# One set of turned rows for two projections, with the norm vectors multiplied into the weights

## The edit

The rows are normalized without a vector (multiplied by the reciprocal root alone), turned once at the boundary, and used by both projections. The vectors arrive as columns, one number for each input channel, and are multiplied into the weights: by ScalarE as the scale of its copy to the high part, in eight pieces of 128x256; by VectorE within its subtraction for the low part; by GpSimd in place, before its subtraction. The second normalization, the second turns and their splits are gone, and the queries' first chunk runs on all 512 tokens in one pass.

```diff
+        def gained(w, k, g):
+            c = {"kv_norm": 0, "b_pre": K}[g] + k
+            return w[:, k * SLICE:(k + 1) * SLICE], mod[:, c:c + 1]
+
+        def gained_low(eng, s, k, g):
+            (src, gain), high = gained(raw[s], k, g), WH[s][:, k * SLICE:(k + 1) * SLICE]
+            return eng.scalar_tensor_tensor(WL[s][:, k * SLICE:(k + 1) * SLICE], src, gain, high.bitcast(F32), ALU.mult, ALU.subtract)
...
+            def pool_gained(s, ks, g):
+                for k in ks:
+                    src, gain = gained(raw[s], k, g)
+                    ins = nc.gpsimd.tensor_scalar(src, src, gain, None, ALU.mult)
+                ins.then_inc(pool_scaled, 1)
+                gained_parts[0] += 1
+                pool.wait_ge(pool_scaled, gained_parts[0])
+                for k in ks:
+                    piece = slice(k * SLICE, (k + 1) * SLICE)
+                    ins = nc.gpsimd.tensor_tensor(WL[s][:, piece], raw[s][:, piece], WH[s][:, piece].bitcast(F32), ALU.subtract)
+                return ins
...
+                    if name == "kv":
+                        ins = pool_gained(0, range(SHARED_AT // SLICE), "kv_norm")
...
+                    if name == "kv":
+                        ins = pool_gained(1, range(h // SLICE, K), "kv_norm")
...
                 if name == "q":
-                    low(0, 0)
-                    low(0, 1)
-                    low(1, 0)
-                    low(1, 1)
+                    pool.wait_ge(w_high[0], B.split[0] + 1)
+                    pool_gained(0, range(K // 2, K), "b_pre").then_inc(z_pool, 1)
+                    pool.wait_ge(z_pool, 8)
+                    pool.wait_ge(z_dve, 8)
+                    pool.sem_inc(w_split[0], 1)
+                    pool.sem_inc(raw_free[0], 1)
+                    for c in range(1, 4):
+                        n, s = B.split[c % 2] + c // 2 + 1, c % 2
+                        pool.wait_ge(w_high[s], n)
+                        pool_gained(s, range(K), "b_pre").then_inc(w_split[s], 1)
...
+            def gained_high(name, i, s, g):
...
+                for k in range(K):
+                    src, gain = gained(raw[s], k, g)
+                    ins = nact(WH[s][:, k * SLICE:(k + 1) * SLICE], src, ACT.Copy, scale=gain)
+                ins.then_inc(w_high[s], 1)
...
-            split_high("kv", 1, 0)
-            high_tile(TR["q"], 0, 4)
-            high_tile(TR["q"], 1, 6)
+            gained_high("q", 0, 0, "b_pre")
             act.wait_ge(used[1], end_use("kv", 1))
             nact(q2raw[:, :, :], PS[:, 2:4, :], ACT.Copy).then_inc(k2_step, 1)
-            split_high("kv", 1, 1)
-            for t in (2, 3):
-                high_tile(TR["q"], t, 2 * t)
+            gained_high("q", 0, 1, "b_pre")
...
+                if q == TR["dn0"]:
+                    v.tensor_scalar(hats[t % 2][:, :], x[:, t, :], stat[:, t, 5:6], None, ALU.mult).then_inc(xhat_ready, 1)
+                    return
...
-            turn_queries(0)
-            turn_queries(1)
             keys(slice(S // 2, S)).then_inc(used[1], 1)
-            turn_queries(2)
-            turn_queries(3)
...
-            queries(0, 0, 2 * K, slice(0, S // 2))
-            pe.wait_ge(h_ready, T * TR["q"] + 4)
-            queries(0, 0, K, slice(S // 2, S))
-            queries(0, K, 2 * K, slice(S // 2, S))
+            queries(0, 0, K)
+            queries(0, K, 2 * K)
```

More of the change, by code:

```diff
@@ L412, in program @@
         K2_RAW, K2_TURN, K2_ROT = 1, 2, 3
-        out_done, y_squared = sem("out_done"), sem("y_squared")
+        out_done, y_squared, pool_scaled = sem("out_done"), sem("y_squared"), sem("pool_scaled")
         PF, n = {}, CREDIT
@@ L418, in program @@
         SG = {"zu": 0}
-        TR = {"eout": 1, "oout": 2, "aout": 3, "dn0": 4, "q": 5, "wo": 6}
+        TR = {"eout": 1, "oout": 2, "aout": 3, "dn0": 4, "wo": 5}
         class Seven:
@@ L641, in ffn @@
                         load(gu, i, s, two_tiles(s, w_gu, i * 256 + s * P, i * 256 + (s * P + D_FF)))
+                sp.wait_ge(h_ready, (4 + 2 * layer) * T)
+                sp.dma_start(gains[:, 0, :], a["f_post"][layer:layer + 1, :].broadcast_to((P, D))).then_inc(gains_in, 16)
                 if layer == 0:
[L643 to L649, removed]
+                    sp.dma_start(mod[:, 0:2 * K], a["gain_cols"]).then_inc(gains_in, 16)
                 for s in range(2):
@@ L654, in ffn @@
                         load(dn, i, s, deep(s, w_dn, i * 4 + (s * 2 - 2)))
-                if layer == 0:
-                    sp.wait_ge(prod_ready, GATED[gu] + F_TILES)
-                    sp.dma_start(gains[:, 2, :], a["b_pre"].broadcast_to((P, D))).then_inc(gains_in, 16)
                 with sp.Fori(3, 6) as i:
@@ L669, in _ @@
                     load("q", i, s, cols(s, w_in["b_w_q"], i * 512 + s * 256))
-            sp.wait_ge(h_ready, 6 * T)
+            sp.wait_ge(h_ready, 5 * T)
             for j, src in ((0, a["b_post"]), (1, a["f_pre"][1:2, :])):
@@ L702, in seven_pool @@
                 pool.wait_ge(h_ready, T * v.q + 2)
-                pool.wait_ge(xhat_ready, T * {"cub": 0, "gu0": 1, "gu1": 4}[v.name] + T)
+                pool.wait_ge(xhat_ready, T * {"cub": 0, "gu0": 1, "gu1": 3}[v.name] + T)
                 for dst, k in ((v.a["a11"], 0), (v.a["a12"], K // 2)):
@@ L732, in seven_pool @@
                         chunk(i, s)
+            gained_parts = [0]
+            def pool_gained(s, ks, g):
[9 more added lines that the diff above has]
+                return ins
             for name, pairs, _ in RING:
@@ L764, in _ @@
                         piece = slice(c, c + SLICE)
+                        if name == "kv":
+                            break
                         ins = nc.gpsimd.tensor_tensor(WL[0][:, piece], raw[0][:, piece], WH[0][:, piece].bitcast(F32), ALU.subtract)
+                    if name == "kv":
+                        ins = pool_gained(0, range(SHARED_AT // SLICE), "kv_norm")
                     ins.then_inc(pool_half, 1)
@@ L772, in _ @@
                     h = SHARED_HALF
-                    nc.gpsimd.tensor_tensor(WL[1][:, h:], raw[1][:, h:], WH[1][:, h:].bitcast(F32), ALU.subtract).then_inc(pool_half, 1)
+                    if name == "kv":
+                        ins = pool_gained(1, range(h // SLICE, K), "kv_norm")
+                    else:
+                        ins = nc.gpsimd.tensor_tensor(WL[1][:, h:], raw[1][:, h:], WH[1][:, h:].bitcast(F32), ALU.subtract)
+                    ins.then_inc(pool_half, 1)
                     pool.wait_ge(pool_half, LAT_POOL + 2 * SHARED.index(name) + 3)
@@ L815, in _ @@
                 if name == "q":
-                    low(0, 0)
-                    low(0, 1)
-                    low(1, 0)
-                    low(1, 1)
+                    pool.wait_ge(w_high[0], B.split[0] + 1)
[8 more added lines that the diff above has]
+                        pool_gained(s, range(K), "b_pre").then_inc(w_split[s], 1)
+                        pool.wait_ge(w_split[s], n)
+                        pool.sem_inc(raw_free[s], 1)
                     continue
@@ L853, in split_high @@
                 nact(WH[s][:, 0:n], raw[s][:, 0:n], ACT.Copy).then_inc(w_high[s], 1)
+            def gained_high(name, i, s, g):
+                B = BASE[name]
+                act.wait_ge(w_full[s], B.full[s] + (i + 1) * (16 * B.dmas[s]))
+                act.wait_ge(used[s], B.use[s] + i)
+                act.wait_ge(gains_in, 112)
+                for k in range(K):
+                    src, gain = gained(raw[s], k, g)
+                    ins = nact(WH[s][:, k * SLICE:(k + 1) * SLICE], src, ACT.Copy, scale=gain)
+                ins.then_inc(w_high[s], 1)
             act.dma_start(small[:, :], a["k_small"]).then_inc(small_in, 16)
@@ L1169, in square_last, with next_high @@
                     nact(stat[:, t, 1:2], stat[:, t, 0:1], ACT.Sqrt, bias=stat[:, t, 4:5], scale=1.0 / D).then_inc(sqrt_ready, 1)
+                def next_high(s):
+                    if name == "dn0":
+                        gained_high("kv", 0, s, "kv_norm")
+                    else:
+                        split_high(name, pairs, s)
                 highs() if highs else highs_of(name)
@@ L1182, in boundary @@
                 square_x(T * b + 2, 1)
-                split_high(name, pairs, 0)
+                next_high(0)
                 high_tile(q, 0, 0)
@@ L1187, in boundary @@
                 square_y(3)
-                split_high(name, pairs, 1)
+                next_high(1)
                 square_x(T * b + 3, 2)
@@ L1368, in _ @@
             raw_queries(0)
-            split_high("q", 1, 0)
+            gained_high("q", 1, 0, "b_pre")
             weigh2(0)
@@ L1379, in _ @@
                     high_out(g - 1)
-                if b == 1 and g + 1 < KVH:
-                    split_high("q", (g + 1) // 2 + 1, (g + 1) % 2)
+                if b == 1 and g == 0:
+                    gained_high("q", 1, 1, "b_pre")
+                elif b == 1 and g + 1 < KVH:
```

(38 more changed lines are left out.)

## The computation

```python
def rmsnorm(x, g):
    xf = x.astype(jnp.float32)
    r = lax.rsqrt(jnp.mean(xf * xf, axis=-1, keepdims=True) + EPS)
    return (xf * r).astype(x.dtype) * g

kv = rmsnorm(h, kv_norm) @ w_kv                 # 1024 x 512
k_sh, v_sh = jnp.split(kv, 2, axis=-1)
k_sh = partial_rotary(k_sh.reshape(bsz, s, N_KV_HEADS, HEAD_DIM), cos, sin)
q = (rmsnorm(h, b_pre_norm[j]) @ b_w_q[j])      # 1024 x 1024
q = partial_rotary(q.reshape(bsz, s, N_HEADS, HEAD_DIM), cos, sin)
attn = sliding_window_sink_attention(q, k_sh, v_sh, b_sinks[j]) @ b_w_o[j]
```

## Where the time went without the edit

| what | value |
|---|---|
| median of 3 runs | 1785.66 us (1784.97 to 1785.77) |
| span of the profiled execution | 1782.4 us |
| TensorE (PE) busy | 1748.6 us, 98% |
| VectorE (DVE) busy | 1131.5 us, 63% |
| ScalarE (ACT) busy | 829.1 us, 47% |
| GpSimd (POOL) busy | 697.0 us, 39% |
| mean granted TensorE clock | 0.999 |

### Its profile

How to read it: one execution, slowest core, us unless ns; L and a number is a source line. 1 busy time by engine, 2 the same in 40 slices (tenths; PEclk the granted TensorE clock), 3 DMA queues, 4 the chain that set the end, 5 groups by cost and what they waited for, 6 DMA issues and landing times.

```text
span 1782.4 us, 29616 instructions
## 1 busy us (share of the span) xinstructions
PE 1748.6 (98%) x10548; PEld 1530.9 (86%) x10548; DVE 1131.5 (63%) x1943; ACT 829.1 (47%) x1406; POOL 697.0 (39%) x842
## 2 busy tenths in 40 slices
PE   8999999999999999999999999999998999999998
PEld 7888888877888788899899999888965899999887
DVE  7677764676667645898487777313667387877312
ACT  4323321566565543545365555324547455555322
POOL 0000036221011251765366666453323266666461
PEclk9999999999999999999999999999999999999999
DMA  9435654212112143234324333322311124343321
GB/s 370 165 132 152 196 196 181 88 39 73 43 53 62 48 154 95 72 105 132 95 72 118 95 111 113 136 100 76 131 48 48 48 76 114 96 116 94 130 95 71
DMA packets 195431, 193.20 MB, mean 108 GB/s; under 512 B 10898, under 2 KB 167314, under 8 KB 195347
## 3 DMA queue, kind: packets, MB, share of 16 engines
q1 hardware_dynamic: 194914, 191.67, 34.0%
q10 hardware_dynamic: 432, 0.42, 0.1%
HBM read 189.96 MB, written 2.10 MB: 108 GB/s over the span
## 4 chain that ended last, share of the span: by engine, by line
PE 70%; issue 13%; POOL 6%; DVE 6%; ACT 3%; DMA 0%; POOLq 0%; ACTq 0%; DVEq 0%; SPq 0%
PE PS L2267 23%; PE PS L2269 22%; PE PS L2268 22%; POOL slot_low L724 2%; POOL w_low L755 2%; POOL w_low L741 1%; ACT w_high L853 1%; PE PS L2374 1%; POOL gate_sum_a L708 1%; POOL h_sum_low L714 1%; DVE masked L2209 1%; PE PS L2902 0%; PE PS L2890 0%; ACT o_high L1071 0%; DVE x L1679 0%
## 5 line engine op out<-in xcount | busy, mean ns | idle before, releaser
L741 POOL TENSOR_TENSOR w_low<-w_raw,w_high 128x256 fp32r<-128x256 f32 x333 | 274.1, 858 | 568.0 <-ACT w_high L853 542.3
L724 POOL TENSOR_TENSOR slot_low<-w_raw,slot_high 128x256 fp32r<-128x256 f32 x400 | 319.9, 826 | 174.2 <-ACT slot_high L1214 171.4
L853 ACT ACTIVATE w_high<-w_raw 128x2048 fp32r<-128x2048 f32 (+2 forms) x86 | 157.5, 1831 | 305.0 <-PE PS L2269 291.9
L2267 PE MATMUL PS<-h_high,w_high 128*128 128x512 f32 (+1 forms) x688 | 246.7, 359 | 4.3 <-POOLq L759 1.7
L2268 PE MATMUL PS<-h_low,w_high 128*128 128x512 f32 (+1 forms) x688 | 241.0, 350 | 0.0
L2269 PE MATMUL PS<-h_high,w_low 128*128 128x512 f32 (+1 forms) x688 | 240.9, 350 | 0.0
L2267 PE MATMUL PS<-h_sum_high,slot_high 128*128 128x256 f32 x800 | 227.0, 284 | 3.8 <-DVE joined L2023 3.0
L2268 PE MATMUL PS<-h_sum_low,slot_high 128*128 128x256 f32 x800 | 226.4, 283 | 0.0
L2269 PE MATMUL PS<-h_sum_high,slot_low 128*128 128x256 f32 x800 | 226.4, 283 | 0.0
L2267 PE MATMUL PS<-h_high,slot_high 128*128 128x256 f32 x600 | 170.1, 284 | 1.9 <-ACT PS L1228 1.9
L2268 PE MATMUL PS<-h_low,slot_high 128*128 128x256 f32 x600 | 169.8, 283 | 0.0
(11 more groups left out here) (379 smaller groups left out, 4091.3 us busy)
## 6 DMA issues: line engine op xcount, KB each, us to landing
w_raw<-in_f_gate_up SPq DMA_DIRECT2D x88, 512.0 KB, 4.9
w_raw<-in_f_down SPq DMA_DIRECT2D x40, 512.0 KB, 4.2
w_raw<-in_e_w_in SPq DMA_DIRECT2D x32, 512.0 KB, 6.5
gains<-in_ada_t SPq DMA_DIRECT2D x16, 1024.0 KB, 5.0
w_raw<-in_a_w_in SPq DMA_DIRECT2D x24, 512.0 KB, 4.9
w_raw<-in_o_w_in SPq DMA_DIRECT2D x20, 512.0 KB, 4.6
ada_raw<-in_ada_t SPq DMA_DIRECT2D x16, 512.0 KB, 11.5
w_raw<-in_e_w_out SPq DMA_DIRECT2D x16, 512.0 KB, 4.6
```

The source lines that it names most:

```text
L724: ins = nc.gpsimd.tensor_tensor(slotL[j][:, piece], src[:, piece], slotH[j][:, piece].bitcast(F32), ALU.subtract)
L741: ins = nc.gpsimd.tensor_tensor(WL[s][:, piece], raw[s][:, piece], WH[s][:, piece].bitcast(F32), ALU.subtract)
L853: nact(WH[s][:, 0:n], raw[s][:, 0:n], ACT.Copy).then_inc(w_high[s], 1)
L2267: mm(dst, lh, rh, start=first, stop=False, skip_group_check=True)
```

## On the chip

Run time went up by 0.68%.

The changed kernel took 1797.1 us (median of 4 runs, 1795.41 to 1798.17) against 1785.32 us before: ratio 1.0068, interval 1.0055 to 1.0080. It is 11.8 us slower.

A forecast was written before the change was run, and what follows sets the result against it. TensorE was taken to bound the kernel between down projection and attention. Minus 3.5 plus 2.8 plus 1.0 plus 1.8 gave about plus 2 us: 1787.5 us, in effect no change, range 1783.5 to 1792.0.

The forecast's parts named there:

- What bounds the stage, and what leaves it: Between down projection and attention, TensorE bounds the kernel, waiting only 0.60 us; it loses 16 transposes of 1.75 us twice, 3.5 us.
- copy of raw keys: Before attention, the 1.02 us copy, until now hidden under transposes, becomes exposed: plus 1.0 us.
- The price of a multiplication: On GpSimd, before each subtraction of a weight piece: 0.57 us estimated, against 0.858 us for a subtraction.
- The other terms of preparation: In weight preparation, ScalarE's 1.90 us pass becomes eight pieces, about 3.0 us at 0.376 us each.
- cheaper norms: On VectorE, the norms become cheaper but lie off the path; no size was given.
- The waits: TensorE waits 3.4 us for value weights, net plus 2.8; second query chunk plus 1.8; later chunks have slack beside attention.
- The rival outcome that the prediction named, clearly slower: A GpSimd multiplication costs a subtraction's 0.86 us, all three waits grow, 1791 us; chance of slower by over 0.2%: 0.31.

## Review

### Why the prediction was wrong

The main cause of the 11.8 us is GpSimd's multiplication of the weights: 1.01 us for each piece of 128x256, ahead of a subtraction of 0.83 us, on the way of three weight chunks that TensorE then waited for (6.2, 2.2 and 3.5 us). With only these multiplications left out, the changed kernel took 1785.03 us, ratio to the kernel before 1.0003 (0.9994 to 1.0013); with only these multiplications added, the kernel before took 1798.41 us, ratio 1.0078 (1.0061 to 1.0095). Taken apart, each time against the kernel before measured beside it: the shared turns alone gave 2.2 us, the scaled pieces of ScalarE and VectorE cost 2.7, and GpSimd's multiplications, with the waits and the lower clock that they bring, 11.3.

- **What bounds the stage, and what leaves it: right.** The prediction said that TensorE bounds the stage and loses 3.5 us of second turns, while a 1.0 us copy of raw keys is laid bare. With the shared turns alone, and no vector multiplied anywhere, the kernel took 1782.35 us, 2.2 us less than before; the copy's wait measured 1.1 us.
- **The price of a multiplication: the step that failed.** It was estimated at 0.57 us, two thirds of a subtraction, on the argument that it reads one tensor instead of two. It measured 1.01 us (35 of them, 34.8 us). The argument itself fails here: in a single run with three forms of the multiplication an operation on two tensors took 0.71 us, a scalar operation by a column 1.03, and one by a constant still 0.95 us. The Trainium skill, in "GPSIMD Engine Reference", section "Engine selection", calls operations with one input on GpSimd roughly line-rate, and those with two inputs about twice as slow as VectorE's. The rows here show the reverse order for float32 pieces of 256 columns, 1.0 us with one tensor input against 0.71 us with two, and the measurement decides.
- **The other terms of preparation: right in kind, a little low.** ScalarE's eight pieces were put at 3.0 us and took 3.31. VectorE's scaled subtraction stood nowhere in the sum, only its cheaper norms did, as off the path. With GpSimd's multiplications left out, VectorE's six scaled pieces for the keys took 3.53 us where one pass had taken 1.76, and TensorE waited 1.7 us for them.
- **The waits: named, but too small.** The value weights were to cost 3.4 us of waiting and cost 6.2. The wait for the second query chunk was put at 1.8 us and was 3.5. For the first query chunk the sum had no wait, and TensorE waited 2.2 us for it. The waits for both query chunks vanished with the multiplications left out, and that for the values shrank to 0.6 us. By the missed price, five multiplications before the values at 0.44 us more each are 2.2 us, and eight before the second query chunk 3.5 us. Of the latter half shows as a longer wait: the chunk was ready at 1298.8 instead of 1289.7, 9.1 us later than forecast, but the products of the first chunk also ended 7.3 us later. GpSimd also took up the second chunk only after its half of the first, 1.1 us after ScalarE was done with it, where the prediction let ScalarE alone release it.
- **The clock: missing from the sum.** The prediction let products run at full speed after each wait. The granted clock fell from 1.00 to 0.50 in the course of the 6.2 us wait and again behind the 3.5 us wait; value products then started 0.21 instead of 0.12 us apart, and the four products for the rotary partners of the first queries took 3.12 instead of 1.98 us. From these rows the clock cost about 2.7 us. With the two waits filled with transposes the kernel took 1793.76 us, 3.3 us less, or 2.6 less against the kernel before measured beside each. That difference is the clock's only in part, as the clock then fell at another place, the second query chunk's weights came 2.3 us earlier, and the transposes outlasted them by 1.9 us. The Trainium skill, in "TensorE: Matmul & The Clock Gate", Part 1, says that activity releases the throttle and idling brings it back; the trace agrees, with 0.50 in stretches of the first wait and behind both.
- **The rival outcome that the prediction named, clearly slower: the right mechanism, short by 6 us.** It let a multiplication cost as much as a subtraction, 0.86 us, and came to 1791 us. It spoke of three waits that grow, although its own sum has two that hang on the multiplication; the third there is the copy of raw keys, which stayed near its forecast, 1.1 us. The real price was higher still, and it left the clock out. The forecast of about plus 2 us, in effect no change, and the upper bound of 1792 us rested on the price.

### What to carry to other kernels

Price an operation by a row of the same kind on the same engine; where the trace has none, take the dearest neighbour for the likeliest case, because on GpSimd a scalar multiplication (1.03 us) cost more than a two-tensor one (0.71 us). Here the subtraction's 0.86 us would have led to 1791 us, nearer to the 1797.1 measured but still short. Work that moves into the preparation of weights is free only up to the slack of each chunk: compare, chunk by chunk, when its low part is ready and when TensorE needs it. Where TensorE would idle, allow for its lower clock behind the wait, which came behind some waits here and not behind others. Look also for an engine that multiplies within an operation it does anyway: VectorE's scaled subtraction took 0.53 us a piece for the first query chunk (2.12 us for four) where GpSimd's pair took 1.01 plus 0.83. That price holds beside GpSimd's multiplications; with these left out, and GpSimd subtracting at the same time, the same four pieces took 3.68 us.

### What the runs showed of the hardware that was not expected

- GpSimd's scalar multiplication of 128x256 float32 took 0.98 us (eight in 7.87 us, from 1284.29) although VectorE did nothing from 1285.14 to 1296.05, so VectorE's work beside it does not explain the price. In the mean of a run with three forms it took 1.03 us by a column, 0.95 by a constant and 0.71 on two tensors.
- VectorE's scaled subtraction of 128x256 took 0.53 us a piece while GpSimd multiplied by a scalar (four in 2.12 us), and 0.92 us while GpSimd subtracted one tensor from another (four in 3.68 us, with the multiplications left out).
- The lower clock followed shorter waits too: without the multiplications TensorE waited only 0.6 and then 1.7 us, and ran at 0.60 and 0.54 for the next 4 us. In the changed kernel 1.1 and 2.2 us of waiting in front of the first query chunk left the clock at 1.00, and nearly the same two waits, in the run with the long ones filled, were followed by 0.50. What decides between the two was not tried.
- ScalarE's eight scaled pieces of 256 columns took 3.31 us, 0.41 us each, against 1.90 us for the same columns in one pass.
